# Output, gate/up and down projection as Strassen's seven block products

## The chip, the cores and the metric

The kernel runs on one core of a Trainium2 chip. It is one program with five engines that run side by side and wait for each other by semaphores: TensorE (PE, matmuls and, beside them, weight loads), VectorE (DVE), ScalarE (ACT), GpSimd (POOL) and SyncE (SP, here the queue that issues DMAs). The metric is the device time of one execution in microseconds; less is better.

## The reference

One layer of a streaming encoder for 1024 prompt tokens and 32 tokens of a running stream, 1056 in all, in fp32. The part that the change touches, with its width D_MODEL = 1024 and D_FF = 2816:

```
x = x + (g_a * attn_branch + g_b * lru_branch) @ w_o
gate, up = jnp.split(rms_norm(x, ffn_norm) @ w_gate_up, 2, axis=-1)
x = x + (jax.nn.silu(gate) * up) @ w_down
```

Ahead of it lie the input projection, the recurrent branch (RG-LRU) and the windowed attention, which the change leaves alone.

## The kernel before

Everything lies by features: 128 features to the partitions, tokens along the free dimension. `acc` [128, 8, 1056] holds the running activations. Each product of fp32 numbers is made of three matmuls in a faster format: both operands are split into a high half and a low half (what is missing of the high one), and high x high, high x low and low x high are added in a PSUM bank. The weights come from DRAM in units of 128 x 1024 (`wraw`), GpSimd splits each into `wh` and `wl` (`split`, four instructions of 512 each time), two units deep. The tokens are cut into NB = 3 blocks of BW = 352, so `dense_block` issues 8 chunks x 3 matmuls of 352 columns into one bank of six; `down` issues 2 chunks x 3 for each output tile and block, and VectorE adds each result to `acc` (`add_down`).

The order around the change is written out by hand. After the last attention group PE does its down part of the attention projection (`down(oh, ol)`), VectorE adds it and merges both branches tile by tile (L1390, L1392), ScalarE and GpSimd make high and low halves, and the output projection takes the tiles as they come. Its result is added to x (L1411), split unnormalized (`n2h`, `n2l`), and squared and summed (L1401). The factor 1/rms is applied behind the gate/up projection, when VectorE reads the banks (L1430, L1443). The feed-forward part is a loop over 11 groups of two hidden tiles: gate and up for a group, then the down part of the group before it. Each turn of the loop is two groups. SP loads a weight unit when its buffer is free, and at the end stores the eight tiles of `acc`.

The engines obey program order each; a semaphore wait holds all that stands behind it on that engine.

## Time and profile before

| what | value |
|---|---|
| time, median of 3 runs | 1777.89 us (1776.72 to 1778.27) |
| span of the profiled execution | 1775.5 us |
| mean granted TensorE clock | 0.990 |
| PE busy (matmuls) | 1719.3 us |
| DVE, ACT, POOL busy | 978.0, 410.2, 659.6 us |

The span runs from the first to the last instruction of one profiled execution; the runs' times are a little above it. Shares of busy time are averages over stages that have different limits. In the rows, a matmul's own duration is longer than the distance to the next start, because matmuls overlap; pace is read from starts.

### The profile page before, as it was taken

How to read it: one execution, taken by the hardware profiler on the slowest of the kernel's cores; microseconds unless marked ns; L12 is line 12 of the kernel's file. 1: busy time of each engine (PE TensorE's matmuls, PEld its weight loads, DVE VectorE, ACT ScalarE, POOL GpSimd, SP SyncE). 2: the span in 40 equal slices, each digit the busy share in tenths (PEclk: the TensorE clock that was granted, in tenths of full speed). 3: DMA queues.
4: the chain of work that ended last, by engine and by line, in shares of the span. 5: the costliest groups of instructions: out<-in, count | busy, mean ns of one | idle time of the engine just before them, and what ended most of it. 6: DMA issues, size and time to landing. Idle time of an engine off the chain costs nothing.

```text
span 1775.5 us, 30428 instructions
## 1 busy us (share of the span) xinstructions
PE 1719.3 (97%) x10582; PEld 1656.5 (93%) x10582; DVE 978.0 (55%) x1774; ACT 410.2 (23%) x1026; POOL 659.6 (37%) x600
## 2 busy tenths in 40 slices
PE   6999999899999999999979999999999999999999
PEld 5999999899998988888879999999999999999999
DVE  6686574549326885868786553342442443443435
ACT  4354244212215343343313221001001001010010
POOL 5755455232331222131374333332333332333331
PEclk9999999999999999999989999999999999999999
DMA  4111211121321202132333211111111111111112
GB/s 158 48 48 60 59 47 59 51 86 64 97 89 70 73 33 78 33 85 86 110 126 105 75 48 42 43 49 48 48 48 48 38 46 49 48 48 43 44 47 110
DMA packets 48912, 114.92 MB, mean 65 GB/s; under 512 B 14032, under 2 KB 25872, under 8 KB 48672
## 3 DMA queue, kind: packets, MB, share of 16 engines
q1 hardware_dynamic: 25168, 83.43, 14.9%
q10 hardware_dynamic: 23632, 29.93, 5.4%
q8 instruction: 79, 1.29, 0.3%
q14 instruction: 33, 0.27, 0.1%
HBM read 97.84 MB, written 15.76 MB: 64 GB/s over the span
## 4 chain that ended last, share of the span: by engine, by line
PE 84%; DVE 9%; issue 3%; ACT 2%; POOL 1%; DMA 0%; ACTq 0%; DVEq 0%; POOLq 0%; SPq 0%
PE bank L347 83%; DVE qstd L1248 2%; PE bank L537 1%; DVE acc L1138 1%; DVE mg L1390 1%; DVE qt L1262 1%; DVE x L1122 1%; DVE ti L1200 0%; ACT xc L765 0%; POOL wh L299 0%; DVE xc L1192 0%; DVE rt L1243 0%; POOL wl L301 0%; ACT aa L759 0%; DVE xc L1202 0%
## 5 line engine op out<-in xcount | busy, mean ns | idle before, releaser
L299 POOL TENSOR_SCALAR wh<-wraw 128x512 fp32r<-128x512 f32 x284 | 211.6, 745 | 1026.5 <-PE bank L347 1017.2
L347 PE MATMUL bank<-acth,wh 128*128 128x352 f32 x1728 | 571.0, 330 | 15.6 <-issue 5.7
L347 PE MATMUL bank<-acth,wl 128*128 128x352 f32 x1728 | 560.1, 324 | 0.0
L347 PE MATMUL bank<-actl,wh 128*128 128x352 f32 x1728 | 559.5, 324 | 0.0
L301 POOL TENSOR_TENSOR wl<-wraw,wh 128x512 fp32r<-128x512 f32 x284 | 402.5, 1417 | 41.1
L347 PEld LDWEIGHTS bank<-acth,wh 128*128 128x128 f32 x1728 | 327.3, 189 | 21.5 <-issue 16.6
L347 PE MATMUL bank<-n2h,wh 128*128 128x352 f32 x1056 | 341.2, 323 | 4.3 <-POOL wh L299 4.3
L347 PE MATMUL bank<-n2l,wh 128*128 128x352 f32 x1056 | 338.5, 321 | 0.0
L347 PE MATMUL bank<-n2h,wl 128*128 128x352 f32 x1056 | 338.3, 320 | 0.0
L347 PEld LDWEIGHTS bank<-actl,wh 128*128 128x128 f32 x1728 | 328.0, 190 | 3.3
L347 PEld LDWEIGHTS bank<-acth,wl 128*128 128x128 f32 x1728 | 327.4, 189 | 0.3
L1138 DVE TENSOR_TENSOR acc<-bank,acc 128x352 f32<-128x352 f32 x384 | 191.0, 520 | 126.8 <-PE bank L347 126.3
L347 PEld LDWEIGHTS bank<-n2h,wh 128*128 128x128 f32 x1056 | 198.1, 188 | 5.6 <-POOL wh L299 5.5
L347 PEld LDWEIGHTS bank<-n2l,wh 128*128 128x128 f32 x1056 | 198.4, 188 | 0.1
L347 PEld LDWEIGHTS bank<-n2h,wl 128*128 128x128 f32 x1056 | 197.9, 187 | 0.0
L1430 DVE TENSOR_TENSOR sg<-bank,ssum 128x352 f32<-128x352 f32 x66 | 34.4, 524 | 176.0 <-PE bank L347 176.0
L1443 DVE TENSOR_TENSOR tu<-bank,ssum 128x352 f32<-128x352 f32 x66 | 34.6, 525 | 172.5 <-PE bank L347 172.5
L1053 ACT ACTIVATE sg<-sg 128x352 f32<-128x352 f32 x66 | 32.8, 498 | 412.3 <-DVE sg L1430 412.3
L1057 ACT ACTIVATE acth<-tu 128x352 fp32r<-128x352 f32 x66 | 32.9, 498 | 226.5 <-DVE tu L1447 226.5
L347 PE MATMUL bank<-oh,wh 128*128 128x352 f32 x192 | 64.4, 335 | 8.7 <-DVE acc L1138 7.7
L1248 DVE RECIPROCAL qstd<-qstd 128x352 f32<-128x352 f32 x30 | 70.3, 2345 | 3.2 <-ACT qstd L837 3.2
L347 PE MATMUL bank<-ph,wh 128*128 128x352 f32 x192 | 63.3, 330 | 6.6 <-DVE acc L1138 5.7
(148 smaller groups left out, 2049.9 us busy)
## 6 DMA issues: line engine op xcount, KB each, us to landing
wraw<-in_weights SPq DMA_DIRECT2D x142, 512.0 KB, 3.6
mb_scratch<-acc ACTq DMA_DIRECT2D x8, 528.0 KB, 2.7
ta_scratch<-tg ACTq DMA_DIRECT2D x24, 176.0 KB, 1.9
mg<-ta_scratch ACTq DMA_DIRECT2D x8, 528.0 KB, 4.6
mg<-mb_scratch ACTq DMA_DIRECT2D x8, 528.0 KB, 6.0
xr<-in_x ACTq DMA_DIRECT2D x24, 176.0 KB, 2.4
out_y<-acc SPq DMA_DIRECT2D x7, 528.0 KB, 2.7
acc<-in_x SPq DMA_DIRECT2D x2, 1408.0 KB, 13.0
```

What stands on the lines that cost most here:

```text
L299: nc.gpsimd.tensor_scalar(wh[:, u, c], wraw[:, u, c], 1.0, 0.0, ALU.mult, ALU.add).then_inc(split_done, 1)
L301: nc.gpsimd.tensor_tensor(wl[:, u, c], wraw[:, u, c], wh[:, u, c].bitcast(f32), ALU.subtract)\
L347: return nc.tensor.matmul(*args, **kw)
L537: x = nc.tensor.transpose(aux1[0:k, h * 2 * q:(h + 1) * 2 * q], pr[0:2 * q, (i - 2) % 3, h, 0:k], ident[0:2 * q, 0:2 * q])
L1053: f(sg[:, n, :], sg[:, n, :], ACT.Silu).then_inc(silu_done, 1)
L1057: f(hh[:, slot, c, blk(n)], tu[:, (c + n) % 2, :], ACT.Copy).then_inc(hh_done, 1)
L1122: stt(x32[:, c % 4, :], acc[:, c, blk(n)], vt[:, c, V_G1:V_G1 + 1], xstd[:, n, :], ALU.mult, ALU.mult).then_inc(x32_done, 1)
L1138: V.tensor_tensor(a, bank[job.bank][:, 0:BW], a, ALU.add).then_inc(free[job.bank], 1)
L1248: V.reciprocal(qstd[:, k % 2, :], qstd[:, k % 2, :]).then_inc(rrec_done, 1)
L1262: V.tensor_tensor(dst[:, :, k // NB, :], rt1[:, :].rearrange("p (b t) -> p b t", t=HT), qstd[:, k % 2, :].rearrange("p (b t) -> p b t", t= ...
L1430: V.tensor_tensor(sg[:, n, :], bank[job.bank][:, 0:BW], ssum[:, blk(n)], ALU.mult)\
L1443: V.tensor_tensor(tu[:, b, :], bank[job.bank][:, 0:BW], ssum[:, blk(n)], ALU.mult)\
```

## The change

The three projections are computed in pairs of output tiles. For a pair, weights W (two halves of the inner dimension by two output tiles) and activations X (two halves of the inner dimension by two token halves of 528) are 2 x 2 blocks, and seven block products of sums and differences give all four blocks of the result instead of eight products. Each product is 4 chunks of 128 (3 in the last phase) for 2 token blocks of 264, three matmuls each. There are five phases t: output projection (4 pairs), gate/up (22 pairs), and the down projection in three parts of 8, 8 and 6 hidden tiles (4 pairs each), 38 pairs written out without loops.

- Weights: GpSimd makes 4 sums (`w_sum`) and 7 low halves (`w_low`) of a pair, ScalarE the 7 high halves (`w_high`), in 4 slots `wsh`/`wsl`. Pairs are loaded as 1 MB (`praw`).
- Activations: at a phase's start, `acc` is turned in place into seven parts: VectorE makes 4 sums (`x_sum`), ScalarE 7 high halves (`x_high`), VectorE and GpSimd share the low halves (`part_low`, GpSimd those of `POOL_LOWS`).
- Results: ScalarE copies product 0 out, VectorE adds products up (`combine`), products 4, 5 and 6 go on in the banks of 0, 1 and 3. In the output and down projection VectorE first adds the residual tiles (`res`), which SP loads; the running result goes to DRAM after each pair and comes back in the next phase.
- x1 is normalized (`n2`) before its parts are made. The hidden tiles go to DRAM (`h_scratch`) and come back into `acc` for each down phase (`load_hidden`).
- The merge buffer has 4 places instead of 5, loaded by SP.

```diff
@@ -135,7 +135,55 @@
...
 JOBS_A = KC * NB + 2 * NB + 2 * NB
 KVG_DMAS = 16 * 7
-JOBS_F = 2 * (4 * NB + KC * NB)
+OLD_UNITS = 2 * W_O_PAIR
+HALF = T // 2
+QB = HALF // 2
+KQ = 4
+SLOTS = 4
+PRODUCTS = 7
+F_TILES = FF // P
+PAIRS_O, PAIRS_F = KC // 2, F_TILES
+DOWN_ROWS = (4, 4, 3)
+PAIRS_D = KC // 2
+PAIR_F0 = PAIRS_O
+PAIR_D0 = PAIR_F0 + PAIRS_F
+N_PAIRS = PAIR_D0 + PAIRS_D * len(DOWN_ROWS)
+PHASE_FIRST = (0, PAIR_F0, PAIR_D0, PAIR_D0 + PAIRS_D, PAIR_D0 + 2 * PAIRS_D, N_PAIRS)
+PHASES = 5
...
+        def w_part(p, r):
+            return (w_quarter(p, 0, 0), w_sum_of(p, 0), w_sum_of(p, 1), w_quarter(p, 1, 0),
+                    w_quarter(p, 0, 1), w_sum_of(p, 1), w_quarter(p, 1, 1))[r]
+        def w_slot(slots, p, r):
+            return slots[(PRODUCTS * p + r) % SLOTS][:, 0:chunks_of(phase_of(p)) * P].rearrange("p (c n) -> p c n", n=P)
...
@@ -325,18 +437,51 @@
...
+            def w_sum(p, i):
+                if i == 0:
+                    pool.wait_ge(praw_in[p % 2], loads(p))
+                    if p:
+                        pool.wait_ge(wlo_done, PRODUCTS * (p - 1) + 2)
...
+            def w_low(p, r):
+                pool.wait_ge(whi_done, PRODUCTS * p + r + 1)
+                nc.gpsimd.tensor_tensor(w_slot(wsl, p, r), w_part(p, r), w_slot(wsh, p, r).bitcast(f32), ALU.subtract)\
+                    .then_inc(wlo_done, 1)
+            def part_low(t, k):
+                pool.wait_ge(xhi_done, PRODUCTS * t + k + 1)
+                n = chunks_of(t)
+                nc.gpsimd.tensor_tensor(xl[k][:, 0:n, :], x_part(t, k), xh[k][:, 0:n, :].bitcast(f32), ALU.subtract)\
+                    .then_inc(plow_done, 1)
...
+            for p in range(N_PAIRS):
+                t = phase_of(p)
+                for r in range(PRODUCTS):
+                    if r in (0, 1, 2):
+                        w_sum(p, r)
+                    elif r == 4:
+                        w_sum(p, 3)
+                    w_low(p, r)
+                    if t < 2 and p == PHASE_FIRST[t]:
+                        for k in {0: ((3, 0), (4, 3), (5, 4), (6, 5)), 1: ((3, 0), (4, 4), (5, 5))}[t]:
+                            if r == k[0]:
+                                part_low(t, k[1])
+                    if t >= 2 and p == PHASE_FIRST[t] and r in (1, 2):
+                        part_low(t, r + 3)
...
@@ -606,61 +751,45 @@
...
+            def pair(p):
+                t = phase_of(p)
+                for r in range(PRODUCTS):
+                    g = PRODUCTS * p + r
+                    pe.wait_ge(wlo_done, g + 1)
+                    if p == PHASE_FIRST[t]:
+                        if r in POOL_LOWS[t]:
+                            pe.wait_ge(plow_done, nth_low(POOL_LOWS, t, r))
+                        else:
+                            pe.wait_ge(dlow_done, nth_low(DVE_LOWS, t, r))
+                    for n in range(2):
+                        q = 2 * p + n
+                        if p and r < 4:
+                            pe.wait_ge((c11_done, c12_done, u2_done, c21_done)[r], q - 1)
+                        elif r >= 4:
+                            pe.wait_ge((s1_done, u4_done, c22_done)[r - 4], q + 1)
+                        if p == PAIR_F0 and r in (1, 2):
+                            pe.wait_ge(std2_done, (2, 0)[r - 1] + n + 1)
+                        out, x = bank[BANKS[r][n]][:, 0:QB], slice(n * QB, (n + 1) * QB)
+                        parts = [(a, b, k) for k in range(chunks_of(t)) for a, b in ((wsh, xh), (wsh, xl), (wsl, xh))]
+                        for j, (a, b, k) in enumerate(parts):
+                            i = mm(out, a[g % SLOTS][:, k * P:(k + 1) * P], b[r][:, k, x], start=j == 0 and r < 4,
+                                   stop=j == len(parts) - 1, skip_group_check=True)
+                        i.then_inc(mm_done, 1)
...
@@ -1009,63 +1138,91 @@
...
+            def w_high(p, r):
+                g = PRODUCTS * p + r
+                if g == SLOTS - 1:
+                    act.wait_ge(split_done, 4 * OLD_UNITS)
+                elif g >= SLOTS:
+                    act.wait_ge(mm_done, ended(g - SLOTS))
+                if r in (1, 2, 3, 5):
+                    act.wait_ge(wsum_done, 4 * p + {1: 1, 2: 2, 3: 3, 5: 4}[r])
...
+            def x_high(t, k):
+                if k in (1, 2, 3, 6):
+                    act.wait_ge(xsum_done, 4 * t + {1: 1, 2: 2, 3: 3, 6: 4}[k])
+                if t == 0:
+                    act.wait_ge(mg2_done, KC // 2 if k < 2 else KC)
+                    if k == 4:
+                        act.wait_ge(unit_done, OLD_UNITS)
+                elif t == 1:
+                    act.wait_ge(n2_done, {0: 4, 4: 16, 5: 12}.get(k, 8))
+                else:
+                    act.wait_ge(xs_in, 32 * (t - 1))
+                if t:
+                    act.wait_ge(mm_done, ended(PRODUCTS * (PHASE_FIRST[t] - 1) + k))
+                n = chunks_of(t)
+                f(xh[k][:, 0:n, :], x_part(t, k), ACT.Copy).then_inc(xhi_done, 1)
...
+            for p in range(N_PAIRS):
+                t = phase_of(p)
...
+                    x_high(t, 1)
+                for r in range(PRODUCTS):
+                    evict(p, r)
+                    g = PRODUCTS * p + r + SLOTS
+                    if g < PRODUCTS * N_PAIRS:
+                        w_high(*divmod(g, PRODUCTS))
+                    if t < 2 and p == PHASE_FIRST[t]:
+                        for k in {0: (2, 3), 1: (4,), 2: (5, 6)}.get(r, ()):
+                            x_high(t, k)
+                    if t >= 1 and t < PHASES - 1 and p == PHASE_FIRST[t + 1] - 1:
+                        x_high(t + 1, r)
...
@@ -1381,86 +1538,176 @@
...
+            def part_low(t, k):
...
+            def x_sum(t, i):
+                q = [[quarter(t, r, c) for c in range(2)] for r in range(2)]
+                if t == 0:
+                    dve.wait_ge(mg2_done, KC // 2 if i == 0 else KC)
+                elif t == 1:
+                    dve.wait_ge(n2_done, (8, 12, 12, 16)[i])
+                elif i == 0:
+                    dve.wait_ge(xs_in, 32 * (t - 1))
+                if i:
+                    low_done(t, (None, 1, 0, 2)[i])
+                    dve.wait_ge(xsum_done, 4 * t + (0, 1, 2, 3)[i])
+                dst, a, b = ((q[0][1], q[0][1], q[0][0]), (q[0][1], q[1][1], q[0][1]),
+                             (q[0][0], q[0][1], q[0][0]), (q[0][1], q[1][0], q[0][1]))[i]
+                V.tensor_tensor(dst, a, b, ALU.subtract).then_inc(xsum_done, 1)
...
+            def combine(p, r):
...
+                if r == 2:
+                    for n in range(2):
+                        q = 2 * p + n
+                        dve.wait_ge(mm_done, ended(PRODUCTS * p + 2, n))
+                        dve.wait_ge(s1_done, q + 1)
+                        stt(u2(par, n), bank[BANKS[2][n]][:, 0:QB], 0.5 if t == 0 else 1.0, u2(par, n), ALU.mult, ALU.add)\
+                            .then_inc(u2_done, 1)
+                        dve.wait_ge(u2_done, q + 1)
+                        if t != 1 and nres:
+                            dve.wait_ge(v_done, 3 * nres)
+                        stt(u4(par, n), bank[BANKS[1][n]][:, 0:QB], 0.5 if t == 0 else 1.0, u2(par, n), ALU.mult, ALU.add)\
+                            .then_inc(u4_done, 1)
...
+                        dve.wait_ge(res_in, 16 * (nres + 1))
+                        dve.wait_ge(u4_done, 2 * p + 2)
+                        for mm_, h, u in ((1, 1, u4(par)), (0, 1, u2(par)), (1, 0, u2(par))):
+                            a = res[:, mm_, toks(h)]
+                            V.tensor_tensor(a, a, u.rearrange("p n t -> p (n t)"), ALU.add).then_inc(v_done, 1)
+                if r >= 3:
...
+                            if p == 0:
+                                dve.wait_ge(plow_done, len(POOL_LOWS[0]))
+                                dve.wait_ge(dlow_done, len(DVE_LOWS[0]))
+                            stt(acc[:, m + mm_, piece(h, n)], ps, 0.5, a, ALU.mult, ALU.add).then_inc(done, 1)
+                        else:
+                            V.tensor_tensor(a, ps, a, ALU.add).then_inc(done, 1)
+                if t == 0 and r >= 4:
...
+            for p in range(N_PAIRS):
+                t = phase_of(p)
+                if p == PAIR_F0:
+                    rstd2(0)
+                    rstd2(1)
+                    for c in range(4):
+                        n2(c, 0)
+                    rstd2(2)
...
+                    x_sum(1, 0)
+                    for c in range(4, KC):
+                        n2(c, 1)
+                    part_low(1, 1)
+                    x_sum(1, 1)
...
+                    part_low(1, 3)
+                ends = 1 <= t < PHASES - 1 and p == PHASE_FIRST[t + 1] - 1
+                if ends:
+                    x_sum(t + 1, 0)
+                    part_low(t + 1, 1)
+                    x_sum(t + 1, 1)
+                if t >= 2 and p == PHASE_FIRST[t]:
+                    part_low(t, 6)
...
+                for r in range(2, PRODUCTS):
+                    combine(p, r)
...
+                    if ends:
+                        if r == 2:
+                            part_low(t + 1, 0)
+                        if r == 3:
+                            part_low(t + 1, 2)
+                            x_sum(t + 1, 2)
+                        if r == 4:
+                            part_low(t + 1, 3)
+                            x_sum(t + 1, 3)
...
@@ -1474,18 +1721,107 @@
...
+            def load_hidden(t):
+                sp.wait_ge(plow_done, nth_low(POOL_LOWS, t - 1, POOL_LOWS[t - 1][-1]))
+                sp.wait_ge(dlow_done, nth_low(DVE_LOWS, t - 1, DVE_LOWS[t - 1][-1]))
+                i0, n = sum(DOWN_ROWS[:t - 2]), DOWN_ROWS[t - 2]
+                for i in range(2):
+                    sp.wait_ge(h_stored[i], 32 * (i0 + n))
+                for c in range(2):
+                    f0 = 2 * i0 + c
+                    sp.dma_start(acc[:, c * n:(c + 1) * n, :], h_dram[f0:f0 + 2 * n - 1:2].rearrange("i p t -> p i t"))\
+                        .then_inc(xs_in, 16)
...
+                    else:
+                        sp.wait_ge(c21_done, 2 * p)
+                        k = (m - 1) % PAIRS_D
+                        y = y_out if p - 1 >= PHASE_FIRST[PHASES - 1] else x1_dram
+                        sp.dma_start(tiles(y, k), res).then_inc(part_stored, 16)
+                        sp.wait_ge(part_stored, 16 * (p - PAIR_D0))
+                    sp.dma_start(res, tiles(x1_dram, m)).then_inc(res_in, 16)
+                if p + 2 < N_PAIRS:
+                    load_pair(p + 2)
+                if fp == 12:
+                    load_hidden(2)
+                if t >= 2 and t < PHASES - 1 and p == PHASE_FIRST[t] + 1:
+                    load_hidden(t + 1)
+            last = tiles(y_out, PAIRS_D - 1)

```

GpSimd, in the feed-forward loop of the kernel before (`L299` high half, `L301` low half of half a unit; rows without names are its registers):

```order
L299 TENSOR_SCALAR wh<-wraw 128x512 [waits unit_done,small_loaded]
L285 ISA
L301 TENSOR_TENSOR wl<-wraw,wh 128x512 [waits weights_split,small_loaded]
L299 TENSOR_SCALAR wh<-wraw 128x512
```

and in the changed kernel at the first pair of the second down phase (`L458` weight sums, `L462` weight low halves, `L468` low halves of the activations):

```order
L458 TENSOR_TENSOR wsum<-praw 128x512 [waits weight_low,pair_weights_loaded0]
L462 TENSOR_TENSOR wsl<-praw,wsh 128x512 [waits weight_high]
L458 TENSOR_TENSOR wsum<-wsum,praw 128x512 [waits weight_low,weight_sums]
L462 TENSOR_TENSOR wsl<-wsum,wsh 128x512 [waits weight_high]
L468 TENSOR_TENSOR xl<-acc,xh 128x2112 [waits x_part_high]
L458 TENSOR_TENSOR praw<-praw 128x4x128 [waits weight_sums]
L462 TENSOR_TENSOR wsl<-wsum,wsh 128x512 [waits weight_high]
L468 TENSOR_TENSOR xl<-acc,xh 128x2112 [waits x_part_high]
L462 TENSOR_TENSOR wsl<-praw,wsh 128x512 [waits weight_high]
```

Two low halves of the activations now stand between the weight operations. VectorE, before, in the down projection's adds, where nothing else stands between them:

```order
L1138 TENSOR_TENSOR acc<-bank,acc 128x352 [waits job_done] x11
L1138 TENSOR_TENSOR acc<-bank,acc 128x352 [waits unit_done]
```

and in the changed kernel in the last pair of the first down phase (`L1574` sums and `L1552` low halves of the next phase's parts, `L1603`, `L1608`, `L1615`, `L1641` the combines of this pair):

```order
L1574 TENSOR_TENSOR acc<-acc 128x4x528 [waits hidden_loaded]
L1552 TENSOR_TENSOR xl<-acc,xh 128x2112 [waits x_part_high]
L1574 TENSOR_TENSOR acc<-acc 128x4x528 [waits x_sums,x_part_low_dve]
L1603 SCALAR_TENSOR_TENSOR ev<-bank,ev 128x264 [waits first_product_copied,product_done]
L1608 SCALAR_TENSOR_TENSOR ev<-bank,ev 128x264 [waits residual_added,u2_done]
L1603 SCALAR_TENSOR_TENSOR ev<-bank,ev 128x264 [waits first_product_copied,product_done]
L1608 SCALAR_TENSOR_TENSOR ev<-bank,ev 128x264 [waits residual_added,u2_done]
L1615 TENSOR_TENSOR ev<-ev 128x528 [waits u4_done,residual_loaded]
L1615 TENSOR_TENSOR ev<-ev 128x528 x2
L1552 TENSOR_TENSOR xl<-acc,xh 128x2112 [waits x_part_high]
L1641 TENSOR_TENSOR ev<-bank,ev 128x264 [waits residual_added,product_done] x2
L1552 TENSOR_TENSOR xl<-acc,xh 128x2112 [waits x_part_high]
```

The parts of the next phase stand ahead of and between the combines that free PE's banks. ScalarE, in the same pair (`L1151` weight high halves, `L1167` high halves of the activations), where before it only had SiLU and copies of 352:

```order
L1151 ACTIVATE wsh<-praw 128x512 [waits pair_weights_loaded1,product_done]
L1167 ACTIVATE xh<-acc 128x2112 [waits product_done,hidden_loaded,x_sums]
L1151 ACTIVATE wsh<-praw 128x512 [waits pair_weights_loaded0,product_done]
L1167 ACTIVATE xh<-acc 128x2112 [waits product_done,hidden_loaded,x_sums]
L1151 ACTIVATE wsh<-wsum 128x512 [waits weight_sums,product_done]
```

Weight high halves of the next pair stand behind copies that wait for VectorE's sums.

## Rows read from the trace of the kernel before

**Rows 1.** Page: busy time, chain that ended last, and one group of instructions.
```profile
PE 1719.3 (97%) x10582; PEld 1656.5 (93%) x10582; DVE 978.0 (55%) x1774; ACT 410.2 (23%) x1026; POOL 659.6 (37%) x600
...
PE 84%; DVE 9%; issue 3%; ACT 2%; POOL 1%; DMA 0%; ACTq 0%; DVEq 0%; POOLq 0%; SPq 0%
...
L299 POOL TENSOR_SCALAR wh<-wraw 128x512 fp32r<-128x512 f32 x284 | 211.6, 745 | 1026.5 <-PE bank L347 1017.2
```

**Rows 2.** Chain in order of time, 1190 to the end: start, length, what.
```profile
1472.83 137.79 PE bank L347 x864
1610.80 0.63 POOL wh L299
...
1611.78 160.90 PE bank L347 x1008
1772.70 0.53 DVE acc L1138
```

**Rows 3.** PE's instructions in time, with idle time before them, 882 to 930.
```profile
895.98 0.66 PE L347 MATMUL bank<-oh,wh 128*128 128x352 f32 x1 [2.87 <-DVE acc L1138]
...
914.32 0.63 PE L347 MATMUL bank<-acth,wh 128*128 128x352 f32 x1 [3.77 <-DVE acc L1138]
```

**Rows 4.** PE in time, value projection, first and last of 12 matmuls.
```profile
329.71 0.28 PE L347 MATMUL bank<-wh,acth 128*128 128x256 f32 x1
...
331.01 0.28 PE L347 MATMUL bank<-wh,actl 128*128 128x256 f32 x1
```

**Rows 5.** VectorE in time, 876 to 930: start, length, instruction.
```profile
880.79 1.26 DVE L1390 SCALAR_TENSOR_TENSOR mg<-mg,acc 128x1056 f32<-128x1056 f32 x1
882.08 1.26 DVE L1392 TENSOR_TENSOR mg<-mg 128x1056 f32<-128x1056 f32 x1
883.26 1.38 DVE L1138 TENSOR_TENSOR acc<-bank,acc 128x352 f32<-128x352 f32 x3
...
915.07 3.42 DVE L1390 SCALAR_TENSOR_TENSOR mg<-mg,acc 128x1056 f32<-128x1056 f32 x1
918.52 1.55 DVE L1392 TENSOR_TENSOR mg<-mg 128x1056 f32<-128x1056 f32 x1
919.99 1.37 DVE L1138 TENSOR_TENSOR acc<-bank,acc 128x352 f32<-128x352 f32 x3
```

**Rows 6.** GpSimd in time, 876 to 930.
```profile
878.27 0.62 POOL L299 TENSOR_SCALAR wh<-wraw 128x512 fp32r<-128x512 f32 x1
879.04 1.29 POOL L301 TENSOR_TENSOR wl<-wraw,wh 128x512 fp32r<-128x512 f32 x1
...
914.93 2.44 POOL L330 TENSOR_TENSOR actl<-mg,acth 128x1056 fp32r<-128x1056 f32 x1 [2.31 <-ACT acth L1021]
917.34 1.62 POOL L299 TENSOR_SCALAR wh<-wraw 128x512 fp32r<-128x512 f32 x1
919.04 2.18 POOL L301 TENSOR_TENSOR wl<-wraw,wh 128x512 fp32r<-128x512 f32 x1
```

**Rows 7.** ScalarE's groups: busy us, mean ns, idle before.
```profile
L1057 ACT ACTIVATE acth<-tu 128x352 fp32r<-128x352 f32 x66 | 32.9, 498 | 226.5 <-DVE tu L1447 226.5
...
L1021 ACT ACTIVATE acth<-mg 128x1056 fp32r<-128x1056 f32 x8 | 8.7, 1087 | 40.9 <-DVE mg L1392 40.9
```

**Rows 8.** DMA issues: KB each, median us to landing.
```profile
out_y<-acc SPq DMA_DIRECT2D x7, 528.0 KB, 2.7
...
cs<-in_rope ACTq DMA_DIRECT2D x1, 1056.0 KB, 5.1
```

**Rows 9.** Windows: busy us by engine, granted clock, DMA share, GB/s.
```profile
877.00:890.00 13.00, 11.75 (x72) 11.49 (x73) 10.68 (x12) 1.64 (x2) 5.64 (x4) 1.00 0.88 333
...
914.00:918.00 4.00, 3.68 (x13) 3.71 (x14) 3.96 (x4) 0.85 (x1) 3.07 (x2) 0.50 0.00 0
```

**Rows 10.** In time: sum of squares, root and reciprocal, 1010 to 1030.
```profile
1020.10 2.17 PE L347 MATMUL bank<-ssum,small 128*128 128x352 f32 x6
...
1020.89 1.06 ACT L1046 ACTIVATE ssum<-bank 128x352 f32<-128x352 f32 x2 [9.10 <-PE bank L347]
...
1021.38 6.78 DVE L1419 RECIPROCAL ssum<-ssum 128x352 f32<-128x352 f32 x3 [7.47 <-ACT ssum L1046]
```

More of the change, by code:

```diff
@@ L1452, in _ @@
[L1452 to L1463 removed]
+                V.tensor_tensor(acc[:, m, :], acc[:, m, :], mg[:, m % 4, 1, :], ALU.add).then_inc(mg2_done, 1)
```

518 lines of the change are left out of this document (307 added, 211 removed).

## The prediction

> **What bounds the kernel now.** I read the busy shares and the chain first: the matmuls fill 97% of the span and the chain that ended last is 84% PE [rows 1]. Then the chain over the second half, which is the part that changes: one turn of the feed-forward loop is 864 matmuls in 137.79 us with 0.63 us of GpSimd between turns, and the end is 1008 matmuls in 160.90 us [rows 2]. GpSimd idles 1017 us ahead of its splits, waiting for PE [rows 1]. So from about 914 us on nothing but the number and pace of matmuls counts: 352 columns cost 137.79/864 = 159.5 ns. The other stretch with waits is 877 to 914 us, where PE is held five times by VectorE's merge of the two branches (two of them in [rows 3], the longest 3.77 us).
>
> **Matmuls: the gain.** Before: output projection 8x3x8x3 = 576, gate/up 44x3x8x3 = 3168, down 11x8x3x2x3 = 1584, together 5328 of 352 columns, 849.8 us. After: a pair of 128-wide output tiles takes 7 products x 2 token blocks x 4 chunks x 3 = 168 matmuls of 264 columns, 126 in the last phase with 3 chunks; 4 + 22 + 8 pairs of 168 and 4 of 126 are 6216. No row has 264 columns. The nearest has 256, in the value projection: 12 matmuls start within 331.01 - 329.71 = 1.30 us, 118.2 ns each [rows 4]. Between it and 159.5 ns a straight line gives 121.6 ns at 264, a product of 24 matmuls 2.92 us, a pair 20.4 us, a short pair 15.3 us, in all 755.9 us. Gain: 93.9 us. Bounds: no less than at 256 columns, 118.2 ns (735 us), and no more than in proportion from there, 121.9 ns (758 us); I take the line, since 264 lies beside 256.
> The Trainium skill (TensorE: Matmul & The Clock Gate, Back-to-back issue gap) has N/2.4 + 2.5 ns for the isolated full-clock gap. It would be 112.5 ns at 264 and 699 us; at 256 and 352 columns it gives 109 and 149 where this trace has 118.2 and 159.5, so the rows decide.
>
> **Steady pairs: hidden.** What goes away on VectorE and ScalarE (scaling by 1/rms, halves of n2 and of the hidden tiles, 192 adds of the down projection per 8 tiles) waited for PE and frees nothing. Its replacement must fit under the matmuls. Per pair GpSimd has 4 sums and 7 low halves of 512, 1.29 us each [rows 6]: 14.2 of 20.4 us (11 of 15.3 in the short pairs). ScalarE has 7 high halves of 0.63 us (from 0.498 at 352 and 1.087 at 1056 [rows 7]), two evictions and the SiLUs, 8 us. VectorE has 8 to 12 PSUM operations of 0.35 us (three of 352 take 1.38 [rows 5]) and 1.3 to 5 us from SBUF. The fourth slot lets weights be split three products (8.8 us) ahead. In the down phases a pair's residual must return first: ready at +0.9 us, stored and read back. 528 KB lands in 2.7 us, 1056 KB is read in 5.1 [rows 8]; with 528 KB more at 333 GB/s [rows 9] the store is 4.2, so it is back at +10.4; three adds with lock waits end near +15.5, and the seventh product needs the bank at +17.5. Covered, by 2 us only. I cost it at nothing; without that cover it is the rival "residual late". The hidden tiles go out as 2 x 264 KB per gate/up pair and have two pairs' time, 41 us, before their buffers are reused; 1 MB of weights per pair has 20 us for some 5.
>
> **The lock: what the change sets off.** VectorE operations with two SBUF inputs and GpSimd's exclude each other for a whole instruction. A merge of 1056 takes 1.26 us alone and 3.42 us at 915.07, ending one such operation after GpSimd's from 914.93 to 917.37 does; GpSimd's next takes 1.62 in place of 0.62 and then 2.18 in place of 1.29; VectorE's adds from PSUM keep 1.37 us beside it [rows 5, 6]. The Trainium skill (SBUF — State Buffer, SBUF: two separate sides) calls the shared port pair an exclusive lock; by a reading that GpSimd is free because it idles, the boundaries below would be the rival "overlap". Sizes of 2112 (4 chunks x 528), by the same lines: VectorE 2.3, ScalarE 2.0, GpSimd 4.7 us [rows 5 to 7].
>
> **Phase boundaries: the loss.** Each phase needs seven X parts (four sums, seven high halves, seven low halves of 2112); before, the operands were ready as they came. Take the last pair L of a down phase, 0 at its start. VectorE: first sum 1-3.3; low half 1 after product 1 (5.9) has freed the old part and ScalarE has copied, 8.6-11, since that low half stands ahead of the combines in VectorE's order; the next sum and one lock wait, 14.5; then combine 2 with the residual adds, 19; low half 0, 21.3. PE's product 6 of L waits for that combine (22.1 against 17.5). ScalarE stands in order behind the copy of part 3, which needs the third sum, 27.3; so w_high of the next pair's product 1 comes at 30, not 15. GpSimd then has, in order: low half of that weight 33, X part 4 (4.7 us) to 40, a VectorE part 42.3, sum and weight 44.9, X part 5 to 49.6, weight 50.9. PE starts product 0 at 28 (its bank waits for VectorE's late combine 4), 1 at 36, 2 at 45, 3 at 51, then four at 2.9. It ends the next pair at 63.8 against 40.9: +23. Bounds of this term: nothing, if the parts were ready in time, and the whole serial work of both engines at the boundary, 9 x 2.3 on VectorE and 22 x 1.29 + 2 x 4.7 on GpSimd, 58 us, less the 41 us of matmuls beside it is 17 even with no order at all; the orders of ScalarE and GpSimd add the rest. From gate/up to down the same list gives 63.3, +22. Into the last phase everything is 3/4: +18. Two loads of 4.3 and 3.2 MB of activations are queued ahead of a residual: at 333 GB/s 13 and 10 us, which passes the cover of 2 us by 3 and 1: +4.
> From output projection to gate/up nothing overlaps, since all of x1 is normalized first: last combine, square and sum 2.8 us, ones-matmul and root 1.3 (1020.10 to 1021.38 [rows 10]), two reciprocals 1.75 each (2.31 at 352 [rows 10]), four scalings 2.6, copy 2.0, GpSimd low half 4.7: product 0 at about 17. VectorE's list (8 more scalings, 4 sums, 3 low halves, 2 reciprocals, and lock waits) frees products 1, 2, 3 at 27, 34, 41; GpSimd's parts 4 and 5 end at 46 and 54; the first pair ends at 61.4 against 20.4: +41. After such gaps PE runs low: 914 to 918 us is granted 0.50 after 3.77 us idle [rows 3, 9]. Some 1.5 us of it per boundary is in these times.
> Into the output projection. Merge 0 ends at 883.3 [rows 5]; with GpSimd's first seven weight operations against the lock and the sum of 2.3 in between, merge 3 ends near 899, merge 7 near 922.6. Products 0 and 1 run 920 to 928, 2 waits for two sums and a low half (930), 3 for GpSimd (939.5), 4 and 5 for GpSimd again (945.6, 951.7). The first pair ends at 959.
>
> **Sum.** 959 + (755.9 - 20.4) + 41 + 22 + 23 + 18 + 4 + 3.3 for the last combine and store (before 2.8, 1772.70 to the end) = 1805.8 us of span. The profiled run has 1775.5 and the median is 1777.9, so +2.4: **1808 us**, 1.7% slower: 94 us of matmuls saved, some 108 lost at four boundaries, the rest in the first pair.
>
> **Rivals.**
> *Overlap (faster).* The boundaries cost only their ordered dependencies, no lock. Striking the lock waits from the lists gives +31 at the normalization, +12, +13, +10, +4, and 955 for the first pair: 955 + 735.5 + 70 + 3.3 + 2.4 = 1766. It decides at a boundary sum below 78 us. For it: GpSimd idles 1017 us now. Against: the 3.42 us row. 0.19.
> *About the same*, the boundaries between the two sums, at 78: 0.06.
> *Residual late.* If the round trip or the lock takes 2 to 3 us more, each of the 12 down pairs and 3 projection pairs waits for it at the seventh product: 15 x 2 = 30, 1838. For it: a cover of 2 us. 0.13.
> *Pace by the isolated gap.* 112.5 ns would give 1808 - 57 = 1751. That estimate alone comes from the page named above. From rows the same mechanism, a pace without fixed part, is 264/352 of 159.5, 119.6 ns, -12 us: 1796, still slower. 0.03 for the first.
> *The forecast* has 0.59.
>
> **Chances and range.** Slower by over 0.2% 0.59 + 0.13 = 0.72, faster 0.22, within 0.2% 0.06 (0.2% is what a measurement of this kernel can tell). The bounds of the pace are -21 and +2 us, the boundaries are unsure by some 20; 1770 to 1836 leaves out most of the overlap case and the worst of the late residual. The likeliest case alone is 1788 to 1828.
>
> **What would show it.** Matmul pace within a steady pair 121 to 122 ns; PE idle of 10 us or more in pieces at four places, with GpSimd parts of 4.7 us ahead of them and VectorE operations of 2112 stretched to 4 us and more; the first gate/up pair ending some 60 us after the last output-projection product; no PE idle inside steady gate/up pairs. Wrong, if the steady pairs wait (20.4 us exceeded), or if the boundaries sum to under 78 us.

## Result and the profile after

The changed kernel takes 1816.13 us (median of 4 runs, 1813.80 to 1817.86); the kernel before, timed beside it on the same chip, 1777.31 us (1774.42 to 1778.27). The ratio is 1.0215, 95% interval [1.0199, 1.0231]: 2.2% slower. The forecast was 1808 us, 8 us less.

The page of the changed kernel, its busy times and the chain that ended last, as in [rows 1]:

```profile
PE 1665.1 (92%) x11472; PEld 1597.2 (88%) x11472; DVE 1076.7 (59%) x1769; ACT 605.4 (33%) x1336; POOL 994.8 (55%) x727
...
PE 31%; POOL 3%; DVE 3%; issue 2%; DMA 2%; ACT 1%; DVEq 0%; ACTq 0%
```

PE is busy for 54 us less than before and the span is 39.5 us longer: the time in which PE is not busy grew by 94 us. The share of PE in the chain means little here (31% against 84%), since part of a steady stretch is followed through other engines; the order of the chain in time says more. The same chain over the second half, its longest stretches on PE and the one residual that holds PE up: start, length, what.

```profile
1084.76 421.08 PE bank L492 x3456
...
1548.51 33.83 PE bank L492 x264
1582.82 10.59 DMA x_scratch<-ev
1593.42 4.83 DMA ev<-x_scratch
1603.35 10.41 PE bank L492 x72
```

The first line holds the gain: 3456 matmuls of 264 columns without a break, 421.08/3456 = 121.8 ns each (its first 48 are slower; from the start of one steady pair to the next there are 20.39 us, 121.4 ns a matmul). What lies between these stretches is the loss. The waits of PE from 876 us to the end, by what ended them (us in total, times, longest):

```profile
PE bank L492 <- issue: 35.1, 8, 11.0
PE bank L492 <- DVE ev L1641: 20.4, 8, 4.6
PE bank L492 <- POOL wsl L462: 17.2, 6, 4.4
PE bank L492 <- DVE acc L1295: 15.6, 4, 6.8
PE bank L492 <- ACT ev L1197: 5.5, 1, 5.5
```

These five kinds are 93.8 us; some 9 of them (three of the four waits for L1295) are the merge's and were there before, as in [rows 3]. "issue" is time that the profile ascribes to nobody; what it is shows in the rows of the normalization, below. Here is what the four boundaries look like on PE, the first matmul after each wait with the wait in brackets: into the output projection (923 to 958), the normalization (1031 to 1084), from gate/up to down (1515 to 1548), and between the first two down phases (1623 to 1658). These are eight of 35 waits; the one at 1603 is the residual's.

```profile
923.78 0.56 PE L492 MATMUL bank<-xh,wsh 128*128 128x264 f32 x1 [6.76 <-DVE acc L1295]
943.12 0.56 PE L492 MATMUL bank<-xh,wsh 128*128 128x264 f32 x1 [4.62 <-POOL xl L468]
...
1045.98 0.56 PE L492 MATMUL bank<-xh,wsh 128*128 128x264 f32 x1 [11.02 <-issue]
...
1527.16 0.56 PE L492 MATMUL bank<-xh,wsh 128*128 128x264 f32 x1 [5.46 <-ACT ev L1197]
1540.50 0.59 PE L492 MATMUL bank<-xh,wsh 128*128 128x264 f32 x1 [4.37 <-POOL wsl L462]
...
1603.35 0.56 PE L492 MATMUL bank<-xh,wsh 128*128 128x264 f32 x1 [3.55 <-DVE ev L1641]
...
1643.58 0.36 PE L492 MATMUL bank<-xh,wsh 128*128 128x264 f32 x1 [4.58 <-DVE ev L1641]
...
1658.20 0.59 PE L492 MATMUL bank<-xh,wsh 128*128 128x264 f32 x1 [3.30 <-POOL wsl L462]
```

No single wait is large but the one of 11 us. A boundary is a staircase: product after product waits a few microseconds for its own part, weight or bank.

That PE's busy time fell by 54 us only, and not by the 94 that the products save, has its reason behind these waits. Windows of PE there (PE busy, PEld, DVE, ACT, POOL, granted clock, DMA share, GB/s), the first behind the wait of 5.46 us, the second at the end of the same pair:

```profile
1527.20:1529.80 2.60, 2.60 (x12) 2.60 (x13) 2.60 (x2) 2.46 (x3) 1.91 (x1) 0.50 0.00 0
1555.00:1562.00 7.00, 7.00 (x61) 7.00 (x59) 1.88 (x6) 1.30 (x3) 7.00 (x6) 1.00 0.49 151
```

Behind the wait PE has the lower of its two clock levels (0.50, 1.2 of 2.4 GHz), and its matmuls take longer. The two pairs around the boundary from gate/up to down take 61.9 us (1499.83 to 1561.76): 40.8 for 336 matmuls at the steady pace, 14.2 of waits and 6.9 by which matmuls are slower. Over all four boundaries it is 76.7 us of waits and 27.9 of slower matmuls, 104.6 together. Most of the 27.9 should cost nothing of its own, which is argued and not tested: the next product waits for its part in any case. What surely counts lies behind the last wait of a boundary, at 1658.20 for instance 13.0 us for the last four products in place of 11.7.

At the normalization the staircase can be read to a tenth. VectorE, then GpSimd there:

```profile
1054.53 2.35 DVE L1552 TENSOR_TENSOR xl<-acc,xh 128x2112 fp32r<-128x2112 f32 x1
...
1062.87 2.35 DVE L1552 TENSOR_TENSOR xl<-acc,xh 128x2112 fp32r<-128x2112 f32 x1
...
1080.92 5.95 DVE L1552 TENSOR_TENSOR xl<-acc,xh 128x2112 fp32r<-128x2112 f32 x1 [2.03 <-ACT xh L1167]
```

```profile
1041.24 4.64 POOL L468 TENSOR_TENSOR xl<-acc,xh 128x2112 fp32r<-128x2112 f32 x1 [10.86 <-ACT xh L1167]
...
1071.94 4.73 POOL L468 TENSOR_TENSOR xl<-acc,xh 128x2112 fp32r<-128x2112 f32 x1 [13.92 <-ACT xh L1167]
...
1080.00 4.66 POOL L468 TENSOR_TENSOR xl<-acc,xh 128x2112 fp32r<-128x2112 f32 x1
```

GpSimd's low half from 1041.24 ends at 1045.88, and PE starts product 0 at 1045.98; VectorE's end at 1056.88 and 1065.22, PE starts at 1056.99 and 1065.32; GpSimd's last ends at 1084.66, PE starts at 1084.76. What the profile calls "issue" is the wait for the low half of the product's own X part. Two engines stand behind the last row of PE above, the wait that ends at 1658.20. VectorE (DVE) and GpSimd (POOL) between the first two down phases, from the changed kernel's trace in time (start, length):

```profile
1637.39 2.36 DVE L1552 TENSOR_TENSOR xl<-acc,xh 128x2112 fp32r<-128x2112 f32 x1 [1.36 <-ACT xh L1167]
1639.67 3.43 DVE L1574 TENSOR_TENSOR acc<-acc 128x2112 f32<-128x2112 f32 x1
...
1651.52 5.50 DVE L1552 TENSOR_TENSOR xl<-acc,xh 128x2112 fp32r<-128x2112 f32 x1 [7.06 <-ACT xh L1167]
```

```profile
1640.84 6.84 POOL L468 TENSOR_TENSOR xl<-acc,xh 128x2112 fp32r<-128x2112 f32 x1
...
1648.85 1.27 POOL L462 TENSOR_TENSOR wsl<-wsum,wsh 128x512 fp32r<-128x512 f32 x1
1650.08 4.72 POOL L468 TENSOR_TENSOR xl<-acc,xh 128x2112 fp32r<-128x2112 f32 x1
1654.76 3.39 POOL L462 TENSOR_TENSOR wsl<-praw,wsh 128x512 fp32r<-128x512 f32 x1
```

Read them as one pattern, as in [rows 5, 6]. VectorE's low half of 2112 elements takes 2.36 us alone; the one at 1651.52 takes 5.50, and ends 2.2 us after GpSimd's from 1650.08 does (1654.80), which is the length of its own work. GpSimd's next, a weight of 1.27 us, takes 3.39: it ends 1.1 us after VectorE's. One of the two engines works at a time, wherever VectorE reads both its inputs from SBUF. And ScalarE, in its own row of the same stretch, waits for GpSimd's weight sum, which stands behind that 6.84 us part; I had not foreseen this:

```profile
1649.00 0.63 ACT L1151 ACTIVATE wsh<-praw 128x512 fp32r<-128x512 f32 x1 [6.89 <-POOL praw L458]
```

### The profile page after: what moved, and what is told of

It is laid out like the page before. It is cut to its first block and busy times, and to the rows that moved or that the text cites. A ratio compares the mean times of both kernels' runs of the same rounds, so it can differ in the third digit from the quotient of the medians.

```text
span 1815.0 us, 31108 instructions
## 1 busy us (share of the span) xinstructions
PE 1665.1 (92%) x11472; PEld 1597.2 (88%) x11472; DVE 1076.7 (59%) x1769; ACT 605.4 (33%) x1336; POOL 994.8 (55%) x727
## 5 line engine op out<-in xcount | busy, mean ns | idle before, releaser
L492 PE MATMUL bank<-xh,wsh 128*128 128x264 f32 x2072 | 606.7, 293 | 94.1 <-issue 35.1
L492 PE MATMUL bank<-xh,wsl 128*128 128x264 f32 x2072 | 601.6, 290 | 0.0
L492 PE MATMUL bank<-xl,wsh 128*128 128x264 f32 x2072 | 601.3, 290 | 0.0
L492 PEld LDWEIGHTS bank<-xh,wsh 128*128 128x128 f32 x2072 | 404.1, 195 | 100.5 <-issue 82.0
L492 PEld LDWEIGHTS bank<-xl,wsh 128*128 128x128 f32 x2072 | 404.3, 195 | 0.0
L492 PEld LDWEIGHTS bank<-xh,wsl 128*128 128x128 f32 x2072 | 404.1, 195 | 0.0
L492 PE MATMUL bank<-acth,wh 128*128 128x352 f32 x1008 | 337.3, 335 | 12.2 <-issue 5.7
L492 PE MATMUL bank<-acth,wl 128*128 128x352 f32 x1008 | 327.3, 325 | 0.0
L492 PE MATMUL bank<-actl,wh 128*128 128x352 f32 x1008 | 326.5, 324 | 0.0
L462 POOL TENSOR_TENSOR wsl<-praw,wsh 128x512 fp32r<-128x512 f32 (+1 forms) x152 | 222.1, 1461 | 134.8 <-ACT wsh L1151 134.7
L492 PEld LDWEIGHTS bank<-acth,wh 128*128 128x128 f32 x1008 | 190.8, 189 | 17.8 <-issue 12.4
L462 POOL TENSOR_TENSOR wsl<-wsum,wsh 128x512 fp32r<-128x512 f32 (+1 forms) x114 | 156.5, 1372 | 89.9 <-ACT wsh L1151 89.8
L1151 ACT ACTIVATE wsh<-praw 128x512 fp32r<-128x512 f32 (+1 forms) x152 | 93.8, 617 | 214.5 <-PE bank L492 187.6
L1603 DVE SCALAR_TENSOR_TENSOR ev<-bank,ev 128x264 f32<-128x264 f32 x76 | 32.7, 431 | 157.0 <-PE bank L492 157.0
L1151 ACT ACTIVATE wsh<-wsum 128x512 fp32r<-128x512 f32 (+1 forms) x114 | 70.0, 614 | 128.2 <-PE bank L492 89.9
L1167 ACT ACTIVATE xh<-acc 128x2112 fp32r<-128x2112 f32 (+1 forms) x35 | 65.4, 1872 | 81.0 <-DVE acc L1574 72.0
L468 POOL TENSOR_TENSOR xl<-acc,xh 128x2112 fp32r<-128x2112 f32 (+1 forms) x13 | 67.6, 5200 | 36.5 <-ACT xh L1167 36.5
```

Of the source, the lines that this page charges most:

```text
L462: nc.gpsimd.tensor_tensor(w_slot(wsl, p, r), w_part(p, r), w_slot(wsh, p, r).bitcast(f32), ALU.subtract)\
L468: nc.gpsimd.tensor_tensor(xl[k][:, 0:n, :], x_part(t, k), xh[k][:, 0:n, :].bitcast(f32), ALU.subtract)\
L492: return nc.tensor.matmul(*args, **kw)
L1151: f(w_slot(wsh, p, r), w_part(p, r), ACT.Copy).then_inc(whi_done, 1)
L1167: f(xh[k][:, 0:n, :], x_part(t, k), ACT.Copy).then_inc(xhi_done, 1)
L1603: stt(u2(par, n), bank[BANKS[2][n]][:, 0:QB], 0.5 if t == 0 else 1.0, u2(par, n), ALU.mult, ALU.add)\
```

## Experiments

My theory: the steady pairs run as forecast, and the time is lost where a phase begins, because seven X parts must be made there by VectorE and GpSimd, which exclude each other, with ScalarE and the weights in order behind them. The rivals: the loss lies in the steady pairs (the residual's round trip, PE's pace); or the order alone, not the amount of work or the exclusion, makes the staircase. All kernels are the changed one with the edit shown, except the last. Times are medians, with the ratio to the kernel before and its 95% interval. The part of the program ahead of the change varies by up to 5 us between profiled runs, so a second number is given, "counted in the traces": from VectorE's two sums for the output projection (933.59 in the changed kernel, 928.25 to 932.87 in the others) to the end, against 1815.0 - 933.59 = 881.4 us in the changed kernel.

**Make the parts of the down phases tiny.** Sums, high and low halves are made on 8 columns; their instructions, order and semaphores stay.

```diff
+                w = 8 if t >= 2 else HALF
-                V.tensor_tensor(xl[k][:, 0:n, :], x_part(t, k), xh[k][:, 0:n, :].bitcast(f32), ALU.subtract)\
+                V.tensor_tensor(xl[k][:, 0:n, 0:w], x_part(t, k)[:, :, 0:w], xh[k][:, 0:n, 0:w].bitcast(f32), ALU.subtract)\
... (the same for GpSimd's low halves, ScalarE's copies and VectorE's sums)
```

> The sums, high halves and low halves of the activation parts of the three down phases work on 8 columns instead of 528 (these phases then use mostly stale parts; everything else is as in the changed kernel). My theory, that the preparation of the parts in the engines' orders is what the boundaries cost: the three boundaries into and within the down projection, +21, +24 and +16 us in the trace of the changed kernel, go to nearly nothing, 1816 - 58 = about 1758 us, below the kernel before. Rival, that the boundaries wait for the transfers of hidden tiles and residuals or lose by the low clock: these stay, and less than 20 us come back, 1796 or more.

1755.92 us, 0.9889 [0.9873, 0.9906], 60.2 us below the changed kernel (58.1 counted in the traces), near what the three boundaries were forecast to cost (22 + 23 + 18 = 63), and faster than before. After 1500 us its PE waits four times in all; the last two, of 1.22 and 0.31 us, are left out:

```profile
1576.89 0.36 PE L493 MATMUL bank<-xh,wsh 128*128 128x264 f32 x1 [3.56 <-DVE ev L1646]
...
1697.93 0.36 PE L493 MATMUL bank<-xh,wsh 128*128 128x264 f32 x1 [1.17 <-DVE ev L1646]
...
```

No staircase is left: the pairs around the first two of these boundaries take 20.39 us each, as steady ones do, and so does the last pair ahead of the third. The loads of the hidden tiles are whole here, so they are not what the boundaries wait for, and the low clock is gone together with the waits. The four waits are the residual's, and belong to the last experiment but one.

**Which engine's parts.** The same edit on VectorE's sums and low halves alone, then on GpSimd's two low halves alone.

> Only VectorE's sums and low halves of the down phases work on 8 columns; ScalarE's copies and GpSimd's two parts are whole. Theory: VectorE's list is what the boundary starts from (ScalarE waits for its sums, the weights wait for ScalarE), so most goes: 2 to 4 us stay per boundary for GpSimd's two parts, 1816 - 50 = 1766 us. Rival: GpSimd, which the waits of PE name most often in the first pair of a phase, is the bound by its own 9.4 us of parts, and only 20 us come back, 1796 us.

> GpSimd's thirteen activation parts work on 8 columns from the third phase on (six of them, 2 per down phase), VectorE and ScalarE whole. Theory: VectorE's list still holds products 0 and 1 of the next phase, but products 2 and 3 follow at once: 8 to 10 us less per boundary, 1816 - 27 = 1789 us. Rival (GpSimd alone is the bound): the three boundaries go nearly whole, 1816 - 58 = 1758 us.

VectorE's alone tiny: 1767.39 us, 0.9956 [0.9940, 0.9971], 48.7 us off (44.9 in the traces), 50 expected. GpSimd's alone: 1793.01 us, 1.0094 [1.0076, 1.0112], 23.1 us off (19.6 in the traces), 27 expected. Together 71.8 against 60.2 for both at once with ScalarE's: part of it is shared, since each engine's work also delays the other's. VectorE's nine parts a boundary are the larger share. GpSimd's group of six in the changed kernel, over the three boundaries:

```profile
L468 POOL TENSOR_TENSOR xl<-acc,xh 128x2112 fp32r<-128x2112 f32 (+1 forms) x6 | 31.8, 5305 | 0.0
```

It has no idle time ahead of it, and two thirds of its 31.8 us come off the kernel with it.

**Order.** First GpSimd's two X parts moved behind the weights of products 3 and 4.

```diff
-                    if t >= 2 and p == PHASE_FIRST[t] and r in (1, 2):
-                        part_low(t, r + 3)
+                    if t >= 2 and p == PHASE_FIRST[t] and r in (3, 4):
+                        part_low(t, r + 1)
```

> Same work, only GpSimd's order changes: in the first pair of each down phase its two activation parts stand behind the weight low halves 3 and 4, not behind 1 and 2. Theory (order decides): products 2 and 3 no longer wait for GpSimd's 4.7 us parts, the fifth and sixth do; about 5 to 7 us less at each of three boundaries, 1816 - 18 = 1798 us. Rival (sheer amount of serial work on VectorE and GpSimd decides): the same amount stands before the last product, 1814 to 1818 us.

1813.13 us, 1.0199 [1.0179, 1.0218]: 3 us in place of 18 (2.3 in the traces). The expected gain did not come. The wait moved by one product and grew (5.25 us in place of 4.37 at gate/up to down), and the exclusion struck elsewhere. VectorE and GpSimd in this kernel:

```profile
1646.38 6.78 DVE L1552 TENSOR_TENSOR xl<-acc,xh 128x2112 fp32r<-128x2112 f32 x1 [2.38 <-ACT xh L1167]
...
1654.89 8.05 DVE L1615 TENSOR_TENSOR ev<-ev 128x528 f32<-128x528 f32 x3
```

```profile
1646.22 4.74 POOL L468 TENSOR_TENSOR xl<-acc,xh 128x2112 fp32r<-128x2112 f32 x1
1650.92 3.41 POOL L458 TENSOR_TENSOR wsum<-praw,wsum 128x512 f32<-128x512 f32 x1
1654.28 1.27 POOL L462 TENSOR_TENSOR wsl<-praw,wsh 128x512 fp32r<-128x512 f32 x1
1655.51 5.17 POOL L468 TENSOR_TENSOR xl<-acc,xh 128x2112 fp32r<-128x2112 f32 x1
```

ScalarE's wait for GpSimd's sum ahead of the parts is down from 6.89 us to 2.21 (at 1643.86), but it now waits 7.00 for a sum between them (at 1654.42), and VectorE's part that starts at 1646.38 meets GpSimd's. Three adds of 528, 1.95 us where GpSimd is idle (at 1664.62 in the hidden-load experiment below), take 8.05 beside GpSimd's second part. Then all three engines' orders: ScalarE's copy 3 of the last pair one product later, together with copy 4, VectorE's combine 5 ahead of its low half 3 and fourth sum, and GpSimd's as above.

```diff
-                        x_high(t + 1, r)
+                        for k in (0, 1, 2, None, 34, 5, 6)[r:r + 1]:
+                            for kk in {None: (), 34: (3, 4)}.get(k, (k,)):
+                                x_high(t + 1, kk)
...
-                    combine(p, r)
+                    if not (ends and r == 5):
+                        combine(p, r)
+                    if ends and r == 4:
+                        combine(p, 5)
```

> The order of the run before, and in the last pair of a phase ScalarE makes the next pair's weight high half 1 ahead of part 3, parts 3 and 4 together behind it, and VectorE combines product 5 ahead of low half 3 and the fourth sum. Theory: PE's product 1 of the next phase is no longer held by the combine (4.5 us of idle in the trace), and product 0 at the gate/up to down boundary not by the SiLU behind the part (5.5 us); with GpSimd free earlier 2 to 4 us more per boundary than the GpSimd order alone, 1790 us. Rival (amount of work): 1814 to 1818. A middle case is that VectorE's list just ends later elsewhere and the result equals that of the GpSimd order alone.

1806.68 us, 1.0171 [1.0154, 1.0188], 9.5 us off in place of 26 (6.9 in the traces). And with ScalarE's first four weights of the next pair ahead of its copies 3 to 6; this takes the place of ScalarE's order just shown, the other two orders stay:

```diff
-                        x_high(t + 1, r)
+                        for k in ((0,), (1,), (2,), (), (), (), (3, 4, 5, 6))[r]:
+                            x_high(t + 1, k)
```

> The three orders of e6_orders together, and in addition ScalarE, in the last product pair of a stage, makes the first four weight highs of the next pair ahead of its activation highs 3 to 6, so that it doesn't stand behind GpSimd's sums when the weights are due. Theory that the order on ScalarE still costs: 1800 us (1797 to 1803), from 1807 of e6_orders. Rival, that what is left is the amount of VectorE's and GpSimd's work that can't run at once: 1807 (1805 to 1809).

1808.09 us, 1.0170 [1.0151, 1.0188]: nothing more (6.3 in the traces). Its VectorE has a sum of 6.79 us at 1529.90 and one of 6.91 at 1635.84, both beside a GpSimd part, and PE then waits 7.26 us in one piece (at 1537.18). Three orders gave 3, 9 and 8 us of some 60, at most a sixth; that no other order does better isn't shown.

**Is it the exclusion or the amount?** GpSimd's low halves replaced by fills of nearly their length, which read nothing of SBUF. They stand at all three down boundaries; the expectation below names two, and counts two or three.

```diff
+                if t >= 2:
+                    for j, w in enumerate((n, n, 2) if n == 4 else (n, n, 1)):
+                        ...
+                        i = nc.gpsimd.memset(xl[k][:, 0:w, :].bitcast(f32), 0.0)
```

> The changed kernel with GpSimd's low halves of the activation blocks in the two inner down-projection boundaries replaced by three fills of about the same size that read no SBUF (so those low halves hold constants, and part of the output isn't the reference's). GpSimd keeps about the same amount of work, but it no longer reads SBUF while VectorE works. Theory of exclusion between VectorE and GpSimd: VectorE's adds beside it run nearer to their duration alone (2.35 and 1.5 us in place of 5.50 and 4.6), 3 to 6 us less per boundary at two or three boundaries: 1804 us (1800 to 1809). Rival, that the engines only have too much work one after another and don't hold each other up: 1814 to 1818, as the changed kernel.

1800.98 us, 1.0143 [1.0122, 1.0163], 15.2 us below the changed kernel, 12.4 counted in the traces, 4 per boundary. Its VectorE, then its GpSimd, at the place of the rows above:

```profile
1640.36 2.36 DVE L1563 TENSOR_TENSOR xl<-acc,xh 128x2112 fp32r<-128x2112 f32 x1 [5.03 <-ACT xh L1178]
```

```profile
1631.69 4.81 POOL L473 MEMSET xl<- 128x2112 f32 x3
...
1638.92 4.82 POOL L473 MEMSET xl<- 128x2112 f32 x3
```

The part that took 5.50 us takes 2.36, wholly inside a fill of 4.82, and the GpSimd work that took 6.84 takes 4.81. So a fill takes no part in the exclusion. Of what GpSimd's parts cost (19.6 in the traces) 12.4 go when the same time is spent without reading SBUF: two thirds are exclusion, one third is work in the order. (The fills stand in the same place and wait for ScalarE's copy as the parts did; that wait is 0.0 in the group above.)

**The normalization.** The reciprocals and the scalings are made on 8 columns, so that most of n2 is left unscaled.

```diff
-                V.reciprocal(ssum[:, piece(j // 2, j % 2)], ssum[:, piece(j // 2, j % 2)]).then_inc(rstd2_done, 1)
+                c0 = j // 2 * HALF + j % 2 * QB
+                V.reciprocal(ssum[:, c0:c0 + 8], ssum[:, c0:c0 + 8]).then_inc(rstd2_done, 1)
... (the same for the scalings)
```

> The four reciprocals and sixteen scalings between output projection and gate/up work on 8 columns (x1 then goes on almost unnormalized). Theory: VectorE's list at that boundary is what PE waits for; 17 us of it go, and with them 13 to 16 of the 44 us that the boundary costs, 1816 - 15 = 1801 us. Rival: GpSimd's parts 4 and 5 and their place in the order decide from the third product on, so only what stands before product 0 comes back, 6 us: 1810 us.

1805.36 us, 1.0163 [1.0146, 1.0180]: 10.8 us off (8.5 in the traces), between the two. VectorE is rid of two groups of reciprocals of 3.46 us but keeps its sums and low halves, and one group of four scalings gains nothing:

```profile
1034.62 0.64 DVE L1585 SCALAR_TENSOR_TENSOR acc<-acc,vt,ssum 128x8 f32<-128x8 f32 x4
...
1037.57 6.11 DVE L1585 SCALAR_TENSOR_TENSOR acc<-acc,vt,ssum 128x8 f32<-128x8 f32 x4
```

Four such operations, 0.64 us while GpSimd is idle, take 6.11 beside its part (5.95 us from 1036.21). Four of full size in the changed kernel take 2.80 alone and 6.86 beside such a part (at 1042.65). The exclusion is per instruction, and no smaller size removes it. Of the 45 us of this boundary the reciprocals and scalings explain 10.4 (the last pair of the output projection and the first of gate/up take 75.1 us here in place of 85.6; 1.9 of it is lost again elsewhere). The rest, the parts themselves, wasn't taken apart, nor was the way into the output projection.

**The residual behind the hidden load.** The load of 4.3 MB cut to a tile per half.

```diff
-                    f0 = 2 * i0 + c
+                    f0, w = 2 * i0 + c, 1 if t > 2 else n
... (and the load takes w tiles in place of n)
```

> The changed kernel with the load of hidden activations for the later down phases cut to one tile per half, so later phases reuse stale hidden values (the output isn't the reference's). Theory: the residual tile's round trip through DRAM stands behind that load in the queue (10.6 us for its store against 4.1 elsewhere); with a small load the wait of 3.55 us at the seventh product goes to 0 and the span is about 3 to 4 us shorter (1811 to 1813). Rival, that the round trip itself is too long for its place: the wait stays at 3 us or more and the time at 1815 to 1817.

One run, 1816.75 us, span 1814.9 against 1815.0. The theory held for the wait and not for the time. The wait is gone, PE runs through (1547.20 to 1607.30 in one stretch of 480), and from the last wait of the gate/up boundary to the first of the next there are 69.3 us in place of 74.5. But the time came back 50 us later, and more than that: counted in the traces this run is 3.3 us longer than the changed kernel. PE and VectorE in this kernel, then its GpSimd, first and last of the row of operations without a gap:

```profile
1663.86 0.56 PE L492 MATMUL bank<-xh,wsh 128*128 128x264 f32 x1 [8.11 <-DVE ev L1608]
```

```profile
1645.07 17.84 DVE L1552 TENSOR_TENSOR xl<-acc,xh 128x2112 fp32r<-128x2112 f32 x1 [7.07 <-ACT xh L1167]
```

```profile
1643.64 4.73 POOL L468 TENSOR_TENSOR xl<-acc,xh 128x2112 fp32r<-128x2112 f32 x1
1648.34 1.25 POOL L462 TENSOR_TENSOR wsl<-praw,wsh 128x512 fp32r<-128x512 f32 x1
...
1659.43 1.25 POOL L458 TENSOR_TENSOR praw<-praw 128x512 f32<-128x512 f32 x1
```

One VectorE operation of 2.36 us took 17.84. GpSimd finished its part and did ten more operations in that time, each in its time alone (1.25 to 1.28 us), and VectorE got its turn only when GpSimd ran out of work at 1660.7. In the other kernels the turn passed after one or two of them. What decides that, the trace doesn't show.

**The kernel before without its loop turns.** [Rows 2] show 0.63 us of GpSimd between turns of the feed-forward loop, which the change happens to write out.

```diff
-            with pe.Fori(0, FFI // 2) as j:
-                plan.loop(j, 0, JOBS_F, 12)
+            for j in range(FFI // 2):
... (and on ScalarE and VectorE)
```

> The kernel before with its feed-forward loop (5 turns) written out on PE, ScalarE and VectorE, GpSimd's and SP's loops kept. The changed kernel has no loops in this part, so some of what it gains could be the loop turns: each turn of before has about 1.2 us without matmuls. Theory: 5 x 1.2 = 6 us less, 1771 us, so that the pace of blocks and the count of matmuls gave 88 of the 94 us. Rival: the wait at a turn is for GpSimd's split, which still has its loop, and nothing changes, 1777 us.

1770.45 us (1767.98 to 1771.56), 0.9962 [0.9947, 0.9977], as expected. Its PE has one stretch from 914.70 to the end, 851.85 us for 5334 matmuls, 159.7 ns each. So some 6 us of what the changed kernel saves needs no product scheme. Of the kernels that compute the reference's result this is the fastest, ahead of both.

## Why the prediction was right, point by point

- **Pace.** Forecast 121.6 ns, measured 121.4 in a steady pair. The line between two rows of the trace held to 0.2%; over 6216 matmuls that is 1.5 us. An estimate by the isolated gap of the Trainium skill (TensorE: Matmul & The Clock Gate, Back-to-back issue gap), 112.5 ns at 264 columns, is 9 ns below what this trace shows.
- **Steady pairs.** 421 us without a wait: VectorE, ScalarE and GpSimd fit under the matmuls, as forecast. (The forecast has 192 adds of the down projection per 8 hidden tiles; the kernel before has 96, 4 groups of 24. No term of the sum used them.)
- **Into the output projection.** Its last product ends at 1026.95, forecast 1020.3 (959 and three pairs). Of the 6.6 us, 2.8 were there before the changed part begins (the down part of the attention projection starts at 879.85 in this run, at 877.05 in the kernel before). The rest, 3.8, is mine. Products 0, 2 and 3 start at 923.78, 933.82 and 943.12, forecast 920, 930 and 939.5: 1 us of my own. Product 5 starts at 958.33, forecast 951.7, and that is the other 2.8: GpSimd's part for it takes 6.74 us in place of 4.7, behind a VectorE low half that started at 950.29.

```profile
951.49 6.74 POOL L468 TENSOR_TENSOR xl<-acc,xh 128x2112 fp32r<-128x2112 f32 x1
```

- **Normalization.** 65.0 us from the last product to the start of the second gate/up pair (1026.95 to 1091.96), 61.4 forecast: +45 in place of +41.
- **Gate/up to down, down to down, into the last phase.** Two pairs in 61.9, 63.5 and 51.7 us: +21, +23, +16, where the forecast had +22, +23, +18. Between the down phases the first four products start 28.1, 35.8, 42.4 and 50.5 us after the last pair began (1607.75), forecast 28, 36, 45 and 51; the steps are right too, and 1.4 us of slower matmuls stand behind them, forecast 1.5. That the sums were right to 2 us each still owes something to luck: the list had not the 5.46 us wait for ScalarE's eviction, nor ScalarE's wait for GpSimd's sum, and had other waits longer.
- **Residual.** +3 for the first hidden load: PE waits 3.55, and with slower matmuls behind it the pair takes 25.6 us, +5.2. +1 for the second: nothing. Unforeseen, the short pairs wait 1.16 and 0.20 us: a round trip of 4.1 + 4.9 us does not quite fit under a pair of 15.3.
- **Sum.** The four boundaries lost 105 us of a forecast 104 (without the hidden loads); the products saved 94. The span was 1815.0 where the sum said 1805.8. Of the 9.2 us, 6.6 are at the start of the changed part, nearly 4 at the normalization and nearly 4 at the residual; the later boundaries (3) and the pace (1.5) take off some of it.
- **The rivals.** "Overlap" (1766) failed with the rows of 5.50 and 6.84 us. "Residual late" in every pair (1838) failed with 421 us without a wait, and waits of 1.2 us where pairs are short.
- **Where I was wrong.** Not in the forecast but in its reading. I wrote that of each boundary 17 us are serial work "and the orders of ScalarE and GpSimd add the rest". Three new orders gave back 9 us at most; other orders weren't tried. The sums, low halves, combines and weights compete for one turn at SBUF, and a step that is freed of one wait meets the other engine at the next.

## What to carry to other kernels

A product scheme that saves matmuls (seven for eight) turns inputs that were ready one by one into sums of whole inputs: price each point where a phase's inputs become complete, with all its vector work in order, against the matmuls that can cover it, before counting saved matmuls. Here an eighth fewer columns through PE were paid back at four such points in 900 us. By the paces of these traces (159.5 ns before, 121.4 after) the long phase of 22 pairs saves 57 us against 45 lost ahead of it, and the three short ones of 4 pairs save 28 together against 60; no run tests one of them alone. Count VectorE and GpSimd as one engine wherever both read SBUF and VectorE takes two inputs from there, and don't look for the loss in the order alone.
